# Two feed-forward layers in an eight-core kernel: the order of up-projection and down-projection units

**Profiler page.** One profiled execution on the slowest core, in us unless ns is written; L12 is line 12 of the kernel. 1 busy time (PEld: TensorE's weight loads), 2 busy tenths in 40 slices (PEclk: granted clock), 3 DMA queues, 4 the chain that ended last, 5 costly groups with the idle time before them and its releaser, 6 DMA issues.

```text
span 1726.3 us, 16919 instructions; the slowest of 8 cores (1705.7 to 1726.3 us)
## 1 busy us (share of the span) xinstructions
PE 1564.2 (91%) x6676; PEld 1146.2 (66%) x6676; DVE 811.8 (47%) x1133; ACT 427.3 (25%) x752; POOL 1054.9 (61%) x545
## 2 busy tenths in 40 slices
PE   6999899999999999979999999999999999835655
PEld 5787777888888887845678888888857765400101
DVE  1077533566046612986236631664142531395443
ACT  3134442222012202156132210222142521110000
POOL 4666416788788875870458887888726410176752
PEclk9788899999999999989999999999999998755556
DMA  5222102233333332200134333333223268599997
GB/s 161 83 73 86 49 12 88 74 98 98 98 98 98 98 98 74 85 28 10 47 101 158 98 98 98 98 98 98 86 94 115 89 222 300 171 321 327 330 318 237
DMA packets 60287, 216.29 MB, mean 125 GB/s; under 512 B 7120, under 2 KB 8016, under 8 KB 59952
## 3 DMA queue, kind: packets, MB, share of 16 engines
q1 hardware_dynamic: 38880, 141.58, 26.6%
q0 software_dynamic: 18432, 67.12, 11.9%
q10 hardware_dynamic: 2896, 6.52, 1.3%
HBM read 214.79 MB, written 0.26 MB: 125 GB/s over the span
## 4 chain that ended last, share of the span: by engine, by line
PE 76%; DMA 10%; DVE 9%; ACT 3%; issue 2%; POOL 1%; ACTq 0%; POOLq 0%; DVEq 0%
PE bank L384 34%; PE bank L425 29%; DMA expert_rows_b<-in_peer_v,ro_experts 3%; DMA expert_rows_a<-in_peer_v,ro_experts 3%; PE bank L1036 2%; PE bank L1296 2%; DMA w_raw<-in_peer_v,ro_experts 2%; DMA w_hi_spent<-in_peer_v,ro_experts 1%; PE bank L1143 1%; DVE hT_lo L493 1%; DMA X<-in_x 1%; DVE XN L528 1%; DVE at_probs L1079 1%; PE bank L475 1%; PE bank L706 1%
## 5 line engine op out<-in xcount | busy, mean ns | idle before, releaser
L2101 POOL TENSOR_TENSOR w_hi<-w_raw,zero 128x1024 fp32r<-128x1024 f32 x202 | 387.9, 1920 | 452.6 <-PE bank L425 268.1
L2103 POOL TENSOR_TENSOR w_lo<-w_raw,w_hi 128x1024 fp32r<-128x1024 f32 x202 | 509.5, 2522 | 15.9
L384 PE MATMUL bank<-hT_hi,w_hi 128*128 128x512 f32 x848 | 334.5, 394 | 2.3 <-DVE hT_lo L493 2.3
L384 PE MATMUL bank<-hT_lo,w_hi 128*128 128x512 f32 x848 | 333.4, 393 | 0.0
L384 PE MATMUL bank<-hT_hi,w_lo 128*128 128x512 f32 x848 | 333.3, 393 | 0.0
L384 PEld LDWEIGHTS bank<-hT_hi,w_hi 128*128 128x128 f32 x848 | 161.5, 190 | 38.4 <-issue 3.0
L384 PEld LDWEIGHTS bank<-hT_hi,w_lo 128*128 128x128 f32 x848 | 161.5, 190 | 33.5
L384 PEld LDWEIGHTS bank<-hT_lo,w_hi 128*128 128x128 f32 x848 | 161.6, 191 | 33.4 <-issue 0.2
L425 PE MATMUL bank<-w_hi,hT_hi 128*128 128x512 f32 x416 | 170.1, 409 | 1.4 <-DVE hT_lo L1085 1.4
L425 PE MATMUL bank<-w_lo,hT_hi 128*128 128x512 f32 x416 | 168.6, 405 | 0.0
L425 PE MATMUL bank<-w_hi,hT_lo 128*128 128x512 f32 x416 | 168.4, 405 | 0.0
(11 more groups left out here) (413 smaller groups left out, 2046.3 us busy)
## 6 DMA issues: line engine op xcount, KB each, us to landing
w_raw<-in_weights SPq DMA_DIRECT2D x202, 512.0 KB, 3.5
tail_ring<-in_tail_weights SPq DMA_DIRECT2D x27, 512.0 KB, 9.5
hT_hi_spent<-in_tail_weights SPq DMA_DIRECT2D x10, 512.0 KB, 12.2
hT_lo_spent<-in_tail_weights SPq DMA_DIRECT2D x10, 512.0 KB, 12.2
w_raw<-in_tail_weights SPq DMA_DIRECT2D x9, 512.0 KB, 7.4
w_hi_spent<-in_tail_weights SPq DMA_DIRECT2D x7, 512.0 KB, 12.2
w_lo_spent<-in_tail_weights SPq DMA_DIRECT2D x5, 512.0 KB, 12.5
X<-in_x ACTq DMA_DIRECT2D x4, 512.0 KB, 9.8
```

Source lines behind the costliest of these rows:

```text
L384: mm = nc.tensor.matmul(bank[:, 0:n], w[:, s, k * P:(k + 1) * P], h[:, k, 0:n], start=(k == 0 and i == 0), stop=(k == KD - 1 and i == 2))
L2101: nc.gpsimd.tensor_tensor(w_hi[:, s, :], w_raw[:, s, :], zeros, ALU.add).then_inc(w_hi_done, 1)
L2103: nc.gpsimd.tensor_tensor(w_lo[:, s, :], w_raw[:, s, :], w_hi[:, s, :].bitcast(F32), ALU.subtract).then_inc(w_split, 1)
```

**Starting point.**

| what | value |
|---|---|
| time, median of 3 runs | 1725.25 us (1725.19 to 1731.63) |
| the profiled execution's own time | 1728.1 us |
| its span on the slowest core (core 7) | 1726.3 us |
| spans of the eight cores | 1705.7 to 1726.3 us |
| PE busy | 1564.2 us, 91% of the span |
| PEld busy | 1146.2 us, 66% |
| POOL busy | 1054.9 us, 61% |
| DVE busy | 811.8 us, 47% |
| ACT busy | 427.3 us, 25% |
| share of the chain that ended last: up units and others with that helper (L384) | 34% |
| share of the chain: down passes and other passes with that helper (L425) | 29% |

**Computes.**

```python
D_MODEL, SEQ, DEPTH, D_FF = 1024, 512, 2, 2816

def conv_ffn(h, w_up, w_conv, b_conv, w_down):
    u = h @ w_up                                   # 512x1024 @ 1024x5632
    u = lax.conv_general_dilated(u, w_conv[:, None, :], window_strides=(1,), padding=[(1, 1)],
        dimension_numbers=('NWC', 'WIO', 'NWC'), feature_group_count=u.shape[-1]) + b_conv
    val, gate = jnp.split(u, 2, axis=-1)
    return (jax.nn.silu(gate) * val) @ w_down      # 512x2816 @ 2816x1024

def first_block(x, ...):
    for i in range(DEPTH):
        h = rmsnorm(x, norm_mix[i])
        x = x + (gla_mixer(h, ...) if i % 2 == 0 else attn_mixer(h, ...))
        x = x + conv_ffn(rmsnorm(x, norm_ffn[i]), ffn_w_up[i], ffn_w_conv[i], ffn_b_conv[i], ffn_w_down[i])
    return x

def reference(...):
    x = first_block(...)
    return second_block(x, ...)   # mLSTM and stick-breaking mixer, cross-attention, PEER experts
```

**Modification.** The 22 inner tiles of a layer stand in four groups of 6, 5, 6 and 5. The up units of group g (two for each tile) alternate with the down units of group g-1, in TensorE's program, in the weight stream and in VectorE's program: after up tile f of a group with n tiles come the down units j from `f*m//n` up to but without `(f+1)*m//n`, where m is the size of the group before. So group 1 has down units 0, 1, 2, 3 and 4+5 of group 0 behind its five tiles; group 2 has none behind its first tile, and then one of group 1's five behind each; group 3 has units 0, 1, 2, 3 and 4+5 of group 2. The last group's down pass runs as a pass by itself. The number of up units, down units and matmuls is the same as before. The residual is added four times over a layer (32 additions of 128x512) instead of twice (16). In VectorE's program the additions that belong to a down unit stand behind the whole work on the up tile ahead of it.

```diff
--- before.py
+++ after.py
@@ -42,6 +42,7 @@
 FF = 2816
 FF_TILES = FF // P
 FF_GROUP = FF_TILES // 2
+FF_GROUPS = (6, 5, 6, 5)
 AT_H, AT_KV = 8, 2
 AT_SCALE = 128 ** -0.5
 ML_H = 4
@@ -74,6 +75,18 @@
 MIX_UNIT = FFN1_UNIT + FFN_UNITS
 WEIGHT_UNITS = MIX_UNIT + 17
 
+def ffn_tiles(g):
+    first = sum(FF_GROUPS[:g])
+    return range(first, first + FF_GROUPS[g])
+def ffn_downs(g, f):
+    before, tiles = FF_GROUPS[g - 1], FF_GROUPS[g]
+    return range(f * before // tiles, (f + 1) * before // tiles) if g else range(0)
 
 
 TAIL_RING = 5
@@ -940,10 +953,61 @@
             layer = at.ffn
             at.ffn += 1
             pe_norm(pe, at, XN)
-            for g in range(2):
-                for f in range(2 * FF_GROUP):
+            ready = FF_TILES * layer
+            for g in range(len(FF_GROUPS)):
+                for f in range(FF_GROUPS[g]):
                     pe_t_unit(pe, at)
-                pe_n_pass(pe, at, act_hi, act_lo, FF_GROUP, 2, need=(ff_ready, FF_GROUP * (2 * layer + g)))
+                    pe_t_unit(pe, at)
+                    for j in ffn_downs(g, f):
+                        pe_down_unit(pe, at, g - 1, j, ready)
+            last = len(FF_GROUPS) - 1
+            pe_n_pass(pe, at, down_rows(act_hi, last), down_rows(act_lo, last), FF_GROUPS[last], 2, need=(ff_ready, ready + ffn_tiles(last)[0]))
+        def down_rows(act, g):
+            first = ffn_tiles(g)[0] % FF_GROUP
+            return act[:, first:first + FF_GROUPS[g], :]
+        def down_spans(g, j):
+            K = FF_GROUPS[g]
+            (nb0, k0), (nb1, k1) = divmod(2 * j, K), divmod(2 * j + 1, K)
+            return [(nb0, ((k0, 0), (k1, 1)))] if nb0 == nb1 else [(nb0, ((k0, 0),)), (nb1, ((k1, 1),))]
+        def pe_down_unit(pe, at, g, j, ready):
+            K, s = FF_GROUPS[g], at.unit % RING
+            hi, lo = down_rows(act_hi, g), down_rows(act_lo, g)
+            pe.wait_ge(w_split, at.unit + 1)
+            spans = down_spans(g, j)
+            for i, (nb, halves) in enumerate(spans):
+                first, last = halves[0][0], halves[-1][0]
+                if nb == 0:
+                    pe.wait_ge(ff_ready, ready + ffn_tiles(g)[last] + 1)
+                for t in range(TT):
+                    if first == 0:
+                        pe.wait_ge(n_free, at.njob + t - TT + 1)
+                    for kk, part in halves:
+                        w0 = part * 512
+                        for n, (h, w) in enumerate(((hi, w_hi), (hi, w_lo), (lo, w_hi))):
+                            mm = nc.tensor.matmul(PS[4 + t][:, :], h[:, kk, t * P:(t + 1) * P], w[:, s, w0:w0 + 512],
+                                                  start=(kk == 0 and n == 0), stop=(kk == K - 1 and n == 2))
+                    if t == TT - 1 and i == len(spans) - 1:
+                        mm.then_inc(w_used, 1)
+                    elif last == K - 1:
+                        mm.then_inc(n_ready, 1)
+                if last == K - 1:
+                    at.njob += TT
+            down_advance(at, g, j, jobs=0)
+        def down_advance(at, g, j, jobs=TT):
+            spans = down_spans(g, j)
+            for i, (nb, halves) in enumerate(spans):
+                if halves[-1][0] == FF_GROUPS[g] - 1:
+                    at.nready += TT - 1 if i == len(spans) - 1 else TT
+                    at.njob += jobs
+            at.unit += 1
 
         def ffn_load(a, layer):
 
@@ -961,10 +1025,9 @@
                 a.dma_start(place[:, :], T["own_place"]).then_inc(s_in, 16)
                 a.dma_start(mem[:, :, :], T["mem"]).then_inc(m_in, 16)
             a.wait_ge(ff_par, 32 * (layer + 1))
-            for g in range(2):
-                for f in range(FF_GROUP):
-                    n = FF_GROUP * (2 * layer + g) + f
-                    tile = g * FF_GROUP + f
+            for g in range(len(FF_GROUPS)):
+                for f, tile in enumerate(ffn_tiles(g)):
+                    n = FF_TILES * layer + tile
                     for side, y in enumerate((yv, yg)):
                         b = t_result(a, at)
                         if n and side == 0:
@@ -975,19 +1038,32 @@
                     a.wait_ge(t_free, at.tjob)
                     nc.scalar.activation(ys[:, :], yg[:, :], ACT.Silu).then_inc(ff_s, 1)
                     a.wait_ge(ff_w, n + 1)
-                    nc.scalar.activation(act_hi[:, f, :], yw[:, :], ACT.Copy).then_inc(ff_h, 1)
-                if g == 0:
-                    n_advance(at, FF_GROUP, 2, TT)
-            act_added(a, at, FF_GROUP, 2)
+                    nc.scalar.activation(act_hi[:, tile % FF_GROUP, :], yw[:, :], ACT.Copy).then_inc(ff_h, 1)
+                    for j in ffn_downs(g, f):
+                        down_advance(at, g - 1, j)
+            act_added(a, at, FF_GROUPS[-1], 2)
 
         def ffn_dve(v, ch, at, layer):
 
             dve_norm(v, ch, at, X, XN, lambda k: PR("norm_ffn", 8 * layer + k))
             v.wait_ge(ff_par, 32 * (layer + 1))
-            for g in range(2):
-                for f in range(FF_GROUP):
-                    n = FF_GROUP * (2 * layer + g) + f
-                    tile = g * FF_GROUP + f
+            def add_down(g, j):
+                spans = down_spans(g, j)
+                for i, (nb, halves) in enumerate(spans):
+                    if halves[-1][0] == FF_GROUPS[g] - 1:
+                        for t in range(TT):
+                            if t == TT - 1 and i == len(spans) - 1:
+                                v.wait_ge(w_used, at.unit + 1)
+                            else:
+                                v.wait_ge(n_ready, at.nready + t + 1)
+                            x = X[:, t, nb * 512:nb * 512 + 512]
+                            nc.vector.tensor_tensor(x, PS[4 + t][:, :], x, ALU.add).then_inc(n_free, 1)
+                down_advance(at, g, j)
+            for g in range(len(FF_GROUPS)):
+                for f, tile in enumerate(ffn_tiles(g)):
+                    n = FF_TILES * layer + tile
                     for side, y in enumerate((yv, yg)):
                         b = PS[at.tjob % 2]
                         at.unit += 1
@@ -1001,8 +1077,11 @@
                     v.wait_ge(ff_s, n + 1)
                     nc.vector.tensor_tensor(yw[:, :], ys[:, :], yv[:, :], ALU.mult).then_inc(ff_w, 1)
                     v.wait_ge(ff_h, n + 1)
-                    nc.vector.tensor_tensor(act_lo[:, f, :], yw[:, :], act_hi[:, f, :].bitcast(F32), ALU.subtract).then_inc(ff_ready, 1)
-                dve_add(v, at, FF_GROUP, 2)
+                    slot = tile % FF_GROUP
+                    nc.vector.tensor_tensor(act_lo[:, slot, :], yw[:, :], act_hi[:, slot, :].bitcast(F32), ALU.subtract).then_inc(ff_ready, 1)
+                    for j in ffn_downs(g, f):
+                        add_down(g - 1, j)
+            dve_add(v, at, FF_GROUPS[-1], 2)
 
         SC_BANKS = (0, 1, 7, 6)
         SC = len(SC_BANKS)
@@ -2233,11 +2312,13 @@
     def ffn(layer):
         up, down = a["ffn_w_up"][layer], a["ffn_w_down"][layer]
         out = []
-        for g in range(2):
-            lo, hi = g * FF_GROUP * P, (g + 1) * FF_GROUP * P
-            val, gate = t_units(up[:, lo:hi]), t_units(up[:, FF + lo:FF + hi])
-            out.append(np.stack([val, gate], axis=1).reshape(-1, P, UNIT))
-            out.append(n_units(down[lo:hi]))
+        val, gate = t_units(up[:, 0:FF]), t_units(up[:, FF:2 * FF])
+        downs = [n_units(down[ffn_tiles(g)[0] * P:(ffn_tiles(g)[-1] + 1) * P]) for g in range(len(FF_GROUPS))]
+        for g in range(len(FF_GROUPS)):
+            for f, tile in enumerate(ffn_tiles(g)):
+                out += [val[tile:tile + 1], gate[tile:tile + 1]]
+                out += [downs[g - 1][j:j + 1] for j in ffn_downs(g, f)]
+        out.append(downs[-1])
         return out
 
     parts += ffn(0)
```

**Effect.** The kernel now needs 0.65% more time.

| | before | after |
|---|---|---|
| time, median of 40 runs each | 1725.22 us | 1735.27 us |
| ratio of the runs of after to those of before | | 1.0065, 95% interval 1.0047 to 1.0083 |
| spans of the eight cores in the profiled execution | 1705.7 to 1726.3 us | 1712.8 to 1743.1 us |
| PE, DVE, POOL busy on the slowest core | 1564.2, 811.8, 1054.9 us | 1575.2, 818.1, 1052.8 us |

A forecast was written before the change was run, and what follows sets the result against it. The prediction took TensorE to bound the feed-forward before and after; one wait a layer, 4.6 plus 0.15 us, made 2 x 4.75 = 9.5 us on top of 1725.22 us, so 1734.7 us, range 1729 to 1741.

The forecast's parts named there:

- the alternation has nothing to gain: Feed-forward: TensorE is busy 40.00 of 40.00 us at clock 1.00, so alternating units find no waits to fill.
- the additional additions are free: Feed-forward: 16 more residual additions a layer, 0.69 us each, fall on VectorE, off the path with one exception.
- the shared unit of group 1: Down unit 2 of five tiles, directly behind an up tile: its second half waits for VectorE's additions, about 4.6 us.
- How long it waits: Shared down unit: about 4.6 us of wait plus 0.15 for three more additions, 4.75 us in each of two layers.
- The step that carried this: Up tile ahead of the shared unit: `act_lo` takes 0.55 us instead of 2.27, as no GpSimd split starts.
- the sum: Both feed-forward layers: 2 x 4.75 = 9.5 us more, or 12.9 us if `act_lo` keeps its 2.27 us.
- the step that failed: Second half of the shared unit: three more additions at TensorE's own pace add 0.15 us; no slower clock counted.
- The prediction's rival: Tail, where core spans differ by 20 us: absorbs the 9.5 us, giving 1726 us; chance of within 0.5% was 0.39.

**Why the prediction was right, and what it missed.**

**The measured outcome and its cause.** The changed kernel takes 1.0065 of the time before (1.0047 to 1.0083). The loss in the layers is one wait in each: in a group with an odd number of tiles one down unit is shared, that is, it ends the first output half and begins the second in the same four banks. It stands directly behind an up tile, and its second half needs four additions from VectorE, which is still on that tile. TensorE idles 4.34 us and then runs its next 7 to 11 matmuls at half clock. A layer grows from 359.15 us to 365.3 to 366.2 us. With only the four additions moved ahead of VectorE's work on the tile's gate half, all eight cores ran both layers in 359.1 to 359.2 us again.

**That the alternation has nothing to gain.** The prediction read from a stretch with TensorE busy 40 of 40 us at full clock that there is no idle time to fill. Right: with four groups but no alternation, and with the alternation but the four additions moved ahead, so that nothing waits, the layers took 359.1 to 359.2 us, neither more nor less than before.

**That the additional additions are free.** The prediction put the 16 more additions to the residual in a layer on VectorE, off the path. Right. Both of these kernels make 32 additions a layer instead of 16.

**Which unit waits.** The prediction named the shared unit of group 1, the first group of five tiles, and no other. The trace has exactly this wait, once in each layer, 8.7 us in all. With groups of 5, 6, 5 and 6, where two such units a layer stand directly behind an up tile, two waits of 4.34 us appear, in layer 1, and a third of 3.34 us ahead of the last down pass. In the change made two down units stand between the last up tile and that pass and cover its wait; there it is one, which does not.

**How long it waits.** The prediction put 4.75 us on it: 4.6 for the first addition and 0.15 for the three behind it. Measured from one start to the next, the first matmul behind the wait came 4.50 us late. With TensorE's wait filled by 18 matmuls whose results nothing uses, so that the clock stayed at 1.00, a layer took 4.7 us more. The step that carried this was that `act_lo`, VectorE's last operation on an up tile, would shrink once GpSimd had no unit of weights to split beside it. It did, from 2.27 to 0.69 us, where the sum had 0.55; with 2.27 the sum would have been 1.6 us a layer higher. The trace fits what the Trainium skill's "SBUF — State Buffer", section "Who interferes with whom", states: a VectorE instruction with two inputs in SBUF and a GpSimd instruction that reads SBUF exclude each other for the whole of one instruction. By that rule `act_lo` is short when GpSimd is idle, and the trace agrees, with 0.69 us.

**The term that was missing.** This is the step that failed: the sum took the matmuls behind the wait at the full-clock pace. They are slower: after 4.34 us without a matmul the granted clock is 0.50 (1.2 GHz), the matmuls start 0.426 us apart instead of 0.227, and on core 0 the 12 of the second half take 4.94 us instead of 2.72, 2.2 us more. With it the two layers lose 12.4 to 13.3 us in place of the 9.5 of the prediction. Filling the wait took 1.4 to 2.3 us a layer off again and left the wait as long, which shows that the idle time is the cause. The Trainium skill's "TensorE: Matmul & The Clock Gate", section "HAM oscillation — how this bites in real kernels", describes this pattern, there for waits for a DMA: a wait between bursts, after which the matmuls run at the lower clock. The trace agrees, with 0.50 from 504 to 509 us. The trace of the kernel before had it too. In the attention stage TensorE waits 5.0 us for VectorE and the clock behind it is down, on core 0 of the kernel before:

```profile
735.85 3.67 PE L1128 MATMUL bank<-cst,at_qr 128*128 128x128 f32 x16 [5.02 <-DVE at_qr L1121]
```

```profile
core 0: us, PE busy (x) PEld busy (x) DVE busy (x) ACT busy (x) POOL busy (x), PEclk, DMA share, GB/s
700.00:735.00 35.00, 30.10 (x136) 24.40 (x134) 34.32 (x15) 9.68 (x19) 29.24 (x11) 1.00 0.23 79
735.00:752.00 17.00, 13.23 (x35) 7.93 (x36) 12.29 (x21) 6.87 (x14) 11.21 (x4) 0.61 0.06 24
752.00:760.00 8.00, 5.47 (x22) 2.50 (x21) 7.79 (x13) 4.33 (x12) 7.84 (x4) 1.00 0.01 2
```

The right question of a forecast wait of this size was what the matmuls behind such a wait cost in the same trace.

**The total.** 1734.7 us forecast, 1735.27 measured. Part of this closeness is luck: the layers lost 2.9 to 3.8 us more than the sum had, while the medians of the whole kernel differ by 10.05 us and the interval of the ratio is 8.1 to 14.3 us. Both sums, 9.5 and 12.4 to 13.3, lie in it; only the layers tell them apart. Why the medians differ by less than the layers is open. The prediction's rival, that the part behind the layers absorbs the whole loss, did not come true: the time rose, and core 7 took 467.2 us from the mixer's first matmul to the end, before and after.

**What to carry to other kernels.**

Where the engine that bounds a stage is already busy all the time, another order of its work finds no idle time to fill and can bring some in; ask of the new order which consumer of a shared buffer now stands behind a longer job of another engine. Put the small operation that frees a bank ahead of the long job in that engine's program: here four additions moved forward took the wait from 4.34 us to nothing. And price a wait of TensorE of some microseconds with the slow matmuls behind it, read from a wait of like length in the same trace.

**What the runs showed of the hardware beyond the expectation.**

- All twelve waits of 4.34 us on the six cores read were followed by matmuls at the lower clock, for 7 to 11 of them, and a layer lost 1.7 to 2.5 us by it beside the 4.5 us from start to start. The four on the two other cores were too, and so were all 22 waits of this length in the kernel with groups of 5, 6, 5 and 6, where they cost 1.6 to 2.9 us. That kernel also has twelve waits of 3.3 us ahead of the last down pass. Nine of them were followed by the lower clock (0.43 us from start to start), at a cost of 1.7 us each and mostly only behind some matmuls at full pace, six on core 3; three were followed by full pace throughout (0.23 us, layer 1 on cores 4 and 5, layer 2 on core 7). What decides between them stays open.
- Operations of VectorE and GpSimd lengthen each other both ways. With the additions moved ahead, on core 1, VectorE's `ffn_w` and GpSimd's `w_hi`, one half of a split, started within 0.01 us of each other: `ffn_w` took 0.69 us and `w_hi` 2.45 us instead of 1.89. `act_lo`, started 1.4 us later while `w_hi` still ran, took 1.59 us. TensorE waited for neither.
